# A decoder block's attention masks: an AND of the probabilities on VectorE instead of matmuls that add to the scores

**Trace summary.** The page is one execution under the profiler, slowest core; times in us unless marked ns, Lnnn a source line. Parts: engine busy times, 40 slices in busy tenths (PEclk is TensorE's granted clock), DMA queues, the critical chain, the costliest instruction groups (busy, mean ns, idle before and its releaser), DMA issues.

```text
span 1348.9 us, 24165 instructions; the slowest of 8 cores (1333.7 to 1348.9 us)
## 1 busy us (share of the span) xinstructions
PE 1149.0 (85%) x7984; PEld 576.1 (43%) x7984; DVE 879.3 (65%) x1125; ACT 545.6 (40%) x716; POOL 213.8 (16%) x243
## 2 busy tenths in 40 slices
PE   2799997899979999799728888888888599999982
PEld 0355744447535565356413333333333244444430
DVE  1456657675675846657265888988888434666676
ACT  1243242332433333333106888888889221111110
POOL 3232222241322312222000000000002100000001
PEclk9899999999998999899659999999999799999996
DMA  9981101111101101110001001000008920122122
GB/s 166 178 153 17 19 11 29 17 17 17 25 11 22 18 9 25 17 17 10 1 9 32 1 17 17 16 17 1 9 3 133 205 51 0 63 79 73 68 78 78
DMA packets 29751, 58.33 MB, mean 43 GB/s; under 512 B 2496, under 2 KB 10816, under 8 KB 29632
## 3 DMA queue, kind: packets, MB, share of 16 engines
q0 software_dynamic: 22000, 33.38, 16.1%
q1 hardware_dynamic: 7632, 23.41, 5.4%
HBM read 81.76 MB, written 8.39 MB: 67 GB/s over the span
## 4 chain that ended last, share of the span: by engine, by line
PE 65%; DVE 15%; issue 8%; DMA 5%; ACT 4%; POOL 1%; DVEq 1%; another core or an unknown queue 0%; POOLq 0%; ACTq 0%
PE pA L395 25%; PE pA L492 9%; DVE s_arena L782 4%; PE pSS L432 4%; DMA s_XT<-xT 3%; PE pX L395 3%; PE pY L622 2%; PE pSS L622 2%; PE pB L410 2%; PE pA L561 2%; DMA s_arena<-wlp 2%; PE pSS L435 2%; DVE s_arena L895 2%; PE pY L561 1%; PE pT L585 1%
## 5 line engine op out<-in xcount | busy, mean ns | idle before, releaser
L395 PE MATMUL pA<-s_XT,s_wbf 128*128 128x512 bf16 (+1 forms) x1472 | 357.0, 388 | 44.4 <-DMA s_XT<-xT 33.1
L395 PEld LDWEIGHTS pA<-s_XT,s_wbf 128*128 128x128 bf16 x1472 | 140.7, 100 | 228.2 <-issue 83.9
L1021 POOL TENSOR_TENSOR s_arena<-s_arena 128x512 f32<-128x512 bf16 (+1 forms) x120 | 141.7, 1180 | 390.0 <-ACT s_arena L679 368.8
L658 ACT ACTIVATE s_arena<-pSS 128x1024 bf16<-128x1024 f32 x96 | 98.2, 1023 | 150.1 <-PE pSS L445 149.7
L679 ACT ACTIVATE s_arena<-pA,s_cst 128x512 bf16<-128x512 f32 (+1 forms) x120 | 81.1, 676 | 175.7 <-PE pA L395 168.8
L765 DVE TENSOR_TENSOR s_arena<-s_arena 128x512 bf16<-128x512 f32 (+1 forms) x120 | 131.2, 1094 | 19.5 <-DVE s_arena L758 17.3
L492 PE MATMUL pA<-s_wbf,s_XT 128*128 128x128 bf16 x2208 | 142.8, 226 | 0.0
L758 DVE TENSOR_TENSOR s_arena<-pB,s_arena 128x512 f32<-128x512 f32 (+1 forms) x120 | 81.2, 676 | 93.3 <-PE pB L410 89.7
L492 PEld LDWEIGHTS pA<-s_wbf,s_XT 128*128 128x128 bf16 x2208 | 136.6, 127 | 11.2 <-issue 8.6
L395 PE MATMUL pA<-s_XT 128*128 128x512 bf16 x512 | 119.0, 386 | 5.9 <-ACT s_arena L724 5.9
L802 DVE TENSOR_TENSOR s_arena<-pA,s_arena 128x512 bf16<-128x512 f32 (+1 forms) x72 | 48.2, 669 | 85.3 <-PE pA L492 85.1
(11 more groups left out here) (134 smaller groups left out, 1657.8 us busy)
## 6 DMA issues: line engine op xcount, KB each, us to landing
s_wbf<-win POOLq DMA_DIRECT2D x56, 256.0 KB, 3.9
s_XT<-xT POOLq DMA_DIRECT2D x8, 1024.0 KB, 50.0
s_arena<-xres SPq DMA_DIRECT2D x16, 512.0 KB, 3.5
y<-s_arena SPq DMA_DIRECT2D x16, 512.0 KB, 2.6
s_arena<-tab SPq DMA_DIRECT2D x16, 256.0 KB, 9.0
s_XT<-win POOLq DMA_DIRECT2D x16, 256.0 KB, 14.5
s_arena<-wlp POOLq DMA_DIRECT2D x8, 256.0 KB, 15.1
s_arena<-wo POOLq DMA_DIRECT2D x8, 256.0 KB, 22.1
```

The lines of the kernel that those rows point to most:

```text
L395: ins = pe.matmul(dst, lhsT=w[:, 128 * kc:128 * kc + 128], rhs=mov(kc), start=(kc == 0), stop=(kc == 7))
L658: act.activation(out=PP[step % 2], in_=pSS[:, 0:1024], func=AF.Exp, scale=0.125).then_inc(s_ex, 1)
L1021: pool.tensor_tensor(out=t1[rope % NT1][:, 0:cols], in0=kn[rope % NKN][:, 0:cols], in1=tabs[0 if half == "m" else 2][:, c0:c0 + cols], op= ...
```

**Timings so far.**

- time, median of 3 runs: 1350.5 us (1349.69 to 1351.02)
- profiled execution, slowest core: 1348.9 us (cores 1333.7 to 1348.9)
- TensorE busy: 1149.0 us (85%)
- VectorE busy: 879.3 us (65%)
- ScalarE busy: 545.6 us (40%)
- GpSimd busy: 213.8 us (16%)
- mask matmuls, line 432: 192, 62.9 us busy
- attention steps among projections: about 75 to 646 us
- steps of the last unit: about 646 to 682 us

**Reference program.**

```python
DILATION_GROUPS = ((128, 1), (512, 4), (2048, 16))   # (window, dilation), 8 heads of 64 each
...
proj = x @ w_in[l] + b_in[l]
q, k, v, g_attn, u_lru, g_lru, gate_logits = jnp.split(proj, SPLIT_POINTS, axis=-1)
q = rope(...); k = rope(...)
for g, (window, dilation) in enumerate(DILATION_GROUPS):
    o_g, lse_g = dilated_band_attention(q[:, :, g], k[:, :, g], v[:, :, g], window, dilation)
...
# in dilated_band_attention: blocks of 128 queries against [previous, current] 128 keys of a residue
s = jnp.einsum('brnqhd,brnkhd->brnhqk', qb, kw) * (Dh ** -0.5)
dist = qi + BAND_BLOCK - ki
band = (dist >= 0) & (dist <= span)
valid = band[None] & (not_first | (ki >= BAND_BLOCK)[None])
s = jnp.where(valid[None, None, :, None], s, NEG_INF)
p = jnp.exp(s - m)
l = jnp.sum(p, axis=-1, keepdims=True)
o = jnp.einsum('brnhqk,brnkhd->brnqhd', p, vw)
```

**Patch.** The mask is no longer a matmul of an identity with a table of 0 and -1000 that opens each bank of scores; the first score matmul opens it. The table now holds words of all ones or all zeros (made by converting -1 and 0 to 16-bit integers on VectorE at the start, one more constant that ScalarE and VectorE wait for). After the exponential of a step VectorE ANDs the 128x1024 bf16 probabilities, read as 128x2x256 words of 32 bits, with the mask's words in place, and the weighted sums wait for that AND. In VectorE's order the AND of step k stands behind the accumulation of step k-1.

```diff
@@
+        MASK = CB[:, B_MASK:B_MASK + 1024].bitcast(U32)
...
-        NCONST = 5
+        NCONST = 6
...
@@ def scores(u, c):
                 if step:
                     pe.wait_ge(s_ex, step)
-                for hh in range(2):
-                    pe.matmul(pS[hh], lhsT=ident, rhs=mask((0 if d == 16 else 256) if first else 512), start=True, stop=False)
                 pe.wait_ge(s_rope, ROPES[u])
                 for hh in range(2):
-                    pe.matmul(pS[hh][:, 0:128], lhsT=kcol(hh, s0, m0 - 128), rhs=qcol(hh, s0, m0, 128), start=False, stop=False)
+                    pe.matmul(pS[hh][:, 0:128], lhsT=kcol(hh, s0, m0 - 128), rhs=qcol(hh, s0, m0, 128), start=True, stop=False,
+                              skip_group_check=True)
...
@@ def weighted(u, c):
-                bank, P2 = XY[step % 3], PP[step % 2]
+                bank, P2 = XY[step % 3], PP[step % NP]
                 pe.wait_ge(s_vk, VS[u])
-                pe.wait_ge(s_ex, step + 1)
+                pe.wait_ge(s_mk, step + 1)
...
@@ def exps(u, c):
-                if step >= 2:
-                    act.wait_ge(s_pv, step - 1)
-                act.activation(out=PP[step % 2], in_=pSS[:, 0:1024], func=AF.Exp, scale=0.125).then_inc(s_ex, 1)
+                if step >= NP:
+                    act.wait_ge(s_pv, step - NP + 1)
+                act.activation(out=PP[step % NP], in_=pSS[:, 0:1024], func=AF.Exp, scale=0.125).then_inc(s_ex, 1)
...
@@ def dve_program(dve):
+            dve.wait_ge(d_cb, 16)
+            dve.tensor_copy(out=CB[:, B_MASK:B_MASK + 1024].bitcast(I16), in_=CB[:, B_MASK:B_MASK + 1024]).then_inc(s_const, 1)
             dve.wait_ge(s_const, NCONST)
...
+            def keep(u, c):
+
+                step = 8 * u + c
+                d = DILS[u % 3]
+                at = (0 if d == 16 else 128) if (2 * c) % (16 // d) == 0 else 256
+                p = PP[step % NP].bitcast(U32).rearrange("p (a t) -> p a t", a=2)
+                dve.wait_ge(s_ex, step + 1)
+                dve.tensor_tensor(out=p, in0=p, in1=MASK[:, at:at + 256].unsqueeze(1).to_broadcast([128, 2, 256]),
+                                 op=ALU.bitwise_and).then_inc(s_mk, 1)
...
                         if u > 1 and (u - 1) % 3 == 0 and k in (1, 3, 5):
                             finish((u - 1) // 3 - 1, (k + 1) // 2)
+                        if k < 8:
+                            if u == 1 and k == 0:
+                                dve.wait_ge(s_const, NCONST)
+                            keep(u - 1, k)
...
@@ def _consts_bf(flag):
-    NEG = -1000.0
-    cur = np.where(k <= q, 0.0, NEG).astype(np.float32)
-    prev = np.where(k >= q, 0.0, NEG).astype(np.float32)
-    halo = prev if flag > 0.5 else np.full_like(prev, NEG)
+    cur = np.where(k <= q, -1.0, 0.0).astype(np.float32)
+    prev = np.where(k >= q, -1.0, 0.0).astype(np.float32)
+    halo = prev if flag > 0.5 else np.zeros_like(prev)
```

More of the change, by code:

```diff
@@ L8 @@
 BF16 = mybir.dt.bfloat16
+I16 = mybir.dt.int16
+U32 = mybir.dt.uint32
 AF = mybir.ActivationFunctionType
@@ L145, in build @@
         ones64 = CB[:, B_ONES:B_ONES + 64]
-        mask = lambda at: CB[:, B_MASK + at:B_MASK + at + 512]
+        MASK = CB[:, B_MASK:B_MASK + 1024].bitcast(U32)
         xcols = lambda kc, lo, cols: XTv[:, kc, lo:lo + cols]
@@ L157, in build @@
         VT = [cv.bf16(4096) for _ in range(2)]
-        PP = [cv.bf16(1024) for _ in range(2)]
+        NP = 2
+        PP = [cv.bf16(1024) for _ in range(NP)]
         NKN, NT1 = 3, 2
@@ L258, in build @@
         s_ex = sem("s_ex")
+        s_mk = sem("s_mk")
         s_pv = sem("s_pv")
@@ L322, in build @@
             WDONE.append((s_lp, 8 * (c - 40) + 8) if c < 48 else (s_zp, 4 * (c - 48) + 4))
-        ATT_END = [(s_pj, N_PJ), (s_ev, N_PJ - N_V), (s_vk, N_V), (s_rope, N_ROPE), (s_S, 96), (s_ex, 96), (s_pv, 96), (s_acc0, 32),
+        ATT_END = [(s_pj, N_PJ), (s_ev, N_PJ - N_V), (s_vk, N_V), (s_rope, N_ROPE), (s_S, 96), (s_ex, 96), (s_mk, 96), (s_pv, 96), (s_acc0, 32),
                    (s_acc, 64), (s_fin, 48), (s_sg, 16)]
@@ L424, in scores @@
                 step = 8 * u + c
-                first = p0 < d
                 off = 2048 // d
@@ L430, in scores @@
                     pe.wait_ge(s_ex, step)
-                for hh in range(2):
-                    pe.matmul(pS[hh], lhsT=ident, rhs=mask((0 if d == 16 else 256) if first else 512), start=True, stop=False)
                 pe.wait_ge(s_rope, ROPES[u])
                 for hh in range(2):
-                    pe.matmul(pS[hh][:, 0:128], lhsT=kcol(hh, s0, m0 - 128), rhs=qcol(hh, s0, m0, 128), start=False, stop=False)
+                    pe.matmul(pS[hh][:, 0:128], lhsT=kcol(hh, s0, m0 - 128), rhs=qcol(hh, s0, m0, 128), start=True, stop=False,
+                              skip_group_check=True)
                 if s0 == s1:
                     for hh in range(2):
-                        pe.matmul(pS[hh][:, 128:384], lhsT=kcol(hh, s0, m0), rhs=qcol(hh, s0, m0, 256), start=False, stop=False)
+                        pe.matmul(pS[hh][:, 128:384], lhsT=kcol(hh, s0, m0), rhs=qcol(hh, s0, m0, 256), start=False, stop=False,
+                                  skip_group_check=True)
                 else:
                     for hh in range(2):
-                        pe.matmul(pS[hh][:, 128:256], lhsT=kcol(hh, s0, m0), rhs=qcol(hh, s0, m0, 128), start=False, stop=False)
+                        pe.matmul(pS[hh][:, 128:256], lhsT=kcol(hh, s0, m0), rhs=qcol(hh, s0, m0, 128), start=False, stop=False,
+                                  skip_group_check=True)
                     for hh in range(2):
-                        pe.matmul(pS[hh][:, 256:384], lhsT=kcol(hh, s1, m1 - 128), rhs=qcol(hh, s1, m1, 128), start=False, stop=False)
+                        pe.matmul(pS[hh][:, 256:384], lhsT=kcol(hh, s1, m1 - 128), rhs=qcol(hh, s1, m1, 128), start=False, stop=False,
+                                  skip_group_check=True)
                 for hh in range(2):
-                    ins = pe.matmul(pS[hh][:, 384:512], lhsT=kcol(hh, s1, m1), rhs=qcol(hh, s1, m1, 128), start=False, stop=True)
+                    ins = pe.matmul(pS[hh][:, 384:512], lhsT=kcol(hh, s1, m1), rhs=qcol(hh, s1, m1, 128), start=False, stop=True,
+                                    skip_group_check=True)
                 ins.then_inc(s_S, 1)
```

**Effect.** The edit saved 1.7% of the run time.

The changed kernel takes 1327.35 us (median, 1327.09 to 1329.3) against 1350.63 us for the kernel before: 0.9831 of it, 95% interval 0.9816 to 0.9845. That is 23.3 us faster, where 10 us were forecast. Some executions of any of these kernels run with a lower granted clock on one or both halves of the chip and take several per cent longer; the times given here are those of the others.

The account below looks back on a forecast made before the run. TensorE, busy most of the time, set a 51 us ceiling on the gain; VectorE's in-order queue decided where it was kept. Terms 13 - 5 - 13 - 10 + 4 + 1 = -10 us gave 1340 us, range 1322 to 1362 us.

Parts of the forecast that it names:

- The step that failed: the units of dilation 16: Rotary steps of dilation 16: VectorE's 5.66 us period becomes about 6.2 us, losing some 13 us; value-tile steps gain 5 us.
- priced at 0.9 us: VectorE's AND of 512 words a partition: estimated 0.9 us each, between 0.69 undisturbed and 1.55 beside GpSimd, 86 us in all.
- The units of dilation 1: Three later units of dilation 1: VectorE still waits 1.7 us a step, so 24 steps gain 13 us.
- The units of dilation 4: Four units of dilation 4: the AND joins the queue behind the finishing passes; 10 us gained of 17, less 4 us.
- Both terms: Dilation 4: 10 us gained of 17, and 4 us lost where one projection is too short to cover exponential and AND.
- The last unit: Last unit, all exposed: masks took 0.97 us a step, the AND with its handover costs as much, so no gain.
- The start: Start of the kernel: ScalarE now waits for the constants, which may cost 1 us.
- The strongest way to the other side: Rotary tiles of every unit: AND of 1.1 us or more limits VectorE, clock drops, about 1365 us; slower given 0.28.

**Why the change gained 23 us and not 10.**

**The main cause.** The 192 mask matmuls stood in TensorE's queue, which set the pace of most of the attention. Removing them alone, with no AND in their place, took 40.9 us off the kernel. An AND added alone, with the masks kept, cost 17.6 us. The difference, 23.3 us, is the measured gain; each of the two figures is good to about 2 us, so the exact agreement is chance. The AND cost so little because 56 of the 96 ANDs, those beside the projections of dilation 16 and dilation 1, cost 0.7 us together in that run; it was paid in the last unit (5.5 us) and in the units of dilation 4 (10.0 us). With the masks out, from the kernel without an AND to the changed one, the same 56 ANDs cost 2.3 us, the last unit 5.8 us and dilation 4 8.2 us: the two parts do not add exactly stage by stage.

**The step that failed: the units of dilation 16.** The prediction took VectorE's period there, 5.66 us with 0.28 us of it idle, added 0.9 us for the AND, and came to 6.2 us a step and a loss of 13 us in 24 rotary steps, against 5 us gained in the other steps. (Its own figures give 6.28 us, and 8 steps of 0.53 us are 4.2 us, so the loss should have read nearer 11 than 8 us.) Measured were 5.04 to 5.40 us in the first four such steps of a unit on core 0 (in one unit 20.85 us for the four, 22.64 us before, or 0.45 us gained a step), and 14.8 us gained in the four units: 8 us of loss in the sum was a gain of 14.8 us, a miss of 22.8 us. The other units missed by 3.0 and 6.4 us to the other side, and only that kept the total within 14 us of the forecast. The step took VectorE for the limit, and TensorE was: with the masks out and no AND the same steps took 5.04 to 5.13 us, their old 5.66 less the masks' 0.53. Two things were wrong in it.

- The AND was priced at 0.9 us. It takes 0.70 us as a record and 0.60 us in the queue, from its start to the start of the next pass.
- The 5.38 us of work (5.66 less 0.28) were taken as rigid. In them was an addition of 1.55 us that was stretched beside a GpSimd pass. Such an addition ended about 0.55 us behind the GpSimd pass, whether it began 0.16 or 0.90 us after that pass had (so it was with 618 of 619 such additions before and 634 of 635 after, on all eight cores). What is put in front of it on VectorE is paid by the stretch. With the AND alone added, masks kept, the period stayed at 5.66 us: 0.37 us came from the gap before the next product and 0.23 us from the addition, together the 0.60 us of the AND. In the changed kernel VectorE's queue holds in 5.21 us, the mean of four steps, what was forecast at 6.2 us.

**The units of dilation 1** were read rightly in their mechanism, that VectorE waits there (1.7 us a step) and takes the AND, and sized 3 us too high: 13 us of gain were forecast and 10.0 us measured. With the AND left out they gained 10.5 us, so almost nothing was lost to the AND. It was the masks that were worth less than 0.53 us in some of the steps: the last step of a unit, 8.63 us, fell only to 8.50 us, with the AND or without.

**The units of dilation 4** were forecast 6 us faster and came out 0.4 us slower. The first, which has no finishing passes, gained 2.0 us. The other three, in which a reciprocal of 3.34 us and two products run on VectorE between rotary tiles, lost 2.4 us together. The forecast had named the queue behind the finishing passes, but counted 10 of 17 us as gained there and took off 4 us for steps in which one projection is too short to cover exponential and AND. Both terms were too kind: with the masks out and no AND the four units gained 7.8 us, and the AND took 8.2 us back. With the finishing passes cut to 32 columns in both kernels, these three gained 5.1 us. What TensorE saved turned into waiting: its idle time in the three units grew from 36.4 to 48.4 us (mean of eight cores), nearly the 12.7 us that 24 steps of masks had taken; on core 0 the longest wait for the rotary grew from 3.1 to 4.4 us. Even with the masks out and no AND at all they gained only 3.4 us. Putting the AND in front of the finishing passes gave nothing back (177.8 us in place of 174.7); VectorE then idled 2.4 us more for the exponential. The short covers cost too: in the first unit TensorE did not wait for VectorE before and waited 2.1 us for four ANDs after (core 0), and the unit gained 2.0 us where it gained 4.4 us without the AND. TensorE's granted clock plays into single units too: over one of the three it was 0.91 of the full 2.4 GHz before and 0.88 after, a mix of stretches at 2.4 and at 1.2 GHz (core 0; the second column is the length of the stretch, then TensorE's busy time and, further on, the clock), here before

```profile
378.10:434.10 56.00, 44.49 (x402) 24.64 (x403) 34.63 (x36) 19.00 (x25) 12.48 (x13) 0.91 0.10 16
```

and after

```profile
365.30:422.40 57.10, 41.77 (x387) 24.22 (x388) 39.85 (x44) 18.28 (x27) 12.49 (x12) 0.88 0.09 15
```

TensorE is 2.7 us less busy and the unit 1.1 us longer. How much of a unit's length is the pause and how much the lower clock behind it was not separated.

**The last unit** was forecast at no change and gained 0.5 us: 0.97 us of masks at half the clock (granted 0.50) against 0.8 us for the AND and its second handover. **The start** was given 1 us for the constants; the conversion took 0.43 us at 24.30 us, and ScalarE's first eviction, at 26.27 us, was released by TensorE, so it cost nothing there.

**The strongest way to the other side**, an AND of 1.1 us or more that makes VectorE the limit everywhere, did not come: no AND took longer than 0.91 us on any core. Of the lower clock that it named a little was there: the mean granted clock of the two halves of the chip was 0.946 and 0.945 before and 0.939 and 0.938 after. A second AND in each step, which waits for the first and so takes about 0.8 us of the queue, does show that edge: it cost 38.8 us, more than twice the first, and some of the second ANDs met a GpSimd pass and took up to 1.70 us.

**What to carry to other kernels.**

Work moved from a full engine to one that also looks nearly full should be priced by what that engine's passes are made of: idle time and passes stretched by another engine both give way, and only then does the new work lengthen the period. Price the move twice, once with the work taken away and once with it only added; here 40.9 and 17.6 us give the whole to within their noise, though not each stage. And where the second engine already makes the first wait, as behind the finishing passes, the work removed from the first is worth little (3.4 us of 12.7) and the work added to the second is paid for the most part (9.0 us of the 14.4 that 24 ANDs of 0.60 us come to).

**What the runs showed of the hardware that was not expected.**

An addition of two 128x512 f32 tiles in SBUF that took VectorE 0.69 us undisturbed ended about 0.55 us after a GpSimd multiplication that it met, whether that made it 0.81, 0.98, 1.32 or 1.55 us long. The same held for the 40 ANDs that met one in the changed kernel (0.90 us each), and not for a product with one input in PSUM, which took 0.69 us beside GpSimd too. Consecutive independent passes of 0.68 to 0.70 us started 0.60 us apart. A bitwise AND of 128x512 words of 32 bits took the same 0.69 us (median) as an f32 pass of that size.
